# Sixteen conditioning units into the first attention, and output products of one token block into the second

### What does this kernel compute?

```python
mod_lat = jnp.split((act_lat @ ada_w[layer] + ada_b[layer])[:, None, :], 6, axis=-1)
h_lat = modulate(x, g_pre_mix[layer], mod_lat[0], mod_lat[1])
...
x = x + mod_lat[2] * rms_norm(y_lat, g_post_mix[layer])
f_lat = modulate(x, g_pre_ffn[layer], mod_lat[3], mod_lat[4])
...
x = x + mod_lat[5] * f_out
```

### What was edited?

Sixteen of the 24 units of layer 1 leave the rounds of the dense SwiGLU. Eight of them (group 3, in bank 6) stand between the last transposes ahead of the first attention and the turning of the keys; eight (group 4, in bank 7) stand in steps 8 to 15 of the first attention, each between the scores and the turned block, with the turn of group 3 ahead of the first. The turn of group 4 stands among the output products. Group 5 stays in rounds 0 to 7 of the SwiGLU, one unit each. SP loads the units in the new order: eight behind the input projection's weights, then two ahead of each unit of the output projection. The keys are turned into banks 0 and 1. Of the output products of the first attention, units 0 and 1 now take token blocks 0 to 2 first and block 3 afterwards.

In the second attention, block 1's products with units 0, 1 and 2 of the output projection stand in steps 12, 14 and 16, each ahead of the turned block; block 1 uses banks 6 and 7. Behind the attention, block 0 gets units 0 to 2, then, when the last low part is made, unit 3, and block 1 its unit 3.

```diff
-ADA_AFTER = [2, 2, 2, 2] + [1] * 16 + [0, 0]
-ORDER = "a" * 8 + "m" + "a" * 4 + "m" + "aaaam" * 2 + "aaaa" + "m" * 8
+ADA_AFTER = [1] * 8 + [0] * 14
+ORDER = "a" * 8 + "m" + "a" * 4 + "m" + "aaaam" * 2 + "aaaa" + "m" * 4 + "a" * 8 + "aam" * 4
...
-ADA_DONE = [f for f in range(20) if sum(ADA_AFTER[:f + 1]) % 8 == 0]
+ADA_DONE = [7]
...
             for i in range(n + 3):
                 if i < n:
                     scores(i)
+                if step:
+                    step(i)
                 if 2 <= i < n + 2:
                     turn(i - 2)
...
+            for a in range(24, 32):
+                load_ada(sp, a)
             for j in range(4):
+                load_ada(sp, 32 + 2 * j)
+                load_ada(sp, 33 + 2 * j)
                 load_unit(sp, N_ABOUT + j, about[:, 2 * j:2 * j + 2, :])
...
-            att_dve(dve, 0, link, lambda j: vector_low(dve, N_ABOUT + j))
+            def conditioning(i):
+                if i == 4:
+                    rows_copy(dve, 3, 6)
+                if i == 10:
+                    cols_take(dve, 3, 6)
+            att_dve(dve, 0, link, lambda j: vector_low(dve, N_ABOUT + j), conditioning)
+            rows_copy(dve, 4, 7)
+            cols_take(dve, 4, 6)
             vector_low(dve, N_ABOUT + 3)
...
+            pe.wait_ge(s["qk_ready"], 4)
+            for a in range(24, 32):
+                ada(a, 6)
             pe.wait_ge(s["kn_ready"], 1)
+            pe.wait_ge(s["gate_rows"], 1)
             for h in range(4, 6):
                 qk_turn(h)
             pe.wait_ge(s["qk_ready"], 6)
-            att_pe(pe, 0)
+            def conditioning(i):
+                if i == 8:
+                    ada_turn(3, 6)
+                if 8 <= i < 16:
+                    ada(24 + i, 7)
+            att_pe(pe, 0, conditioning)
...
             for j in range(2):
                 unit_ready(pe, N_ABOUT + j)
-                for b in range(NB):
-                    last = about_block(j, b)
-                last.then_inc(unit_used, 1)
+                for b in range(NB - 1):
+                    about_block(j, b)
+                if j == 0:
+                    pe.wait_ge(s["cols_taken"], 4)
+                    ada_turn(4, 6)
+            pe.wait_ge(s["cols_taken"], 5)
+            for j in range(2):
+                about_block(j, NB - 1).then_inc(unit_used, 1)
...
-            att_pe(pe, 1)
-            pe.wait_ge(att[1]["low"], 8)
...
-            for j in range(2):
-                unit_ready(pe, N_MLA + 9 + j)
-                for b in range(LB):
-                    last = wo_block(j, b)
-                last.then_inc(unit_used, 1)
-            for b in range(LB):
-                for j in (2, 3):
-                    if b == 0:
-                        unit_ready(pe, N_MLA + 9 + j)
-                    last = wo_block(j, b)
-                    if b == LB - 1:
-                        last.then_inc(unit_used, 1)
-                if b < LB - 1:
-                    last.then_inc(s["y_done"], 1)
+            def second_block(i):
+                if i in (12, 14, 16):
+                    j = (i - 12) // 2
+                    pe.wait_ge(att[1]["low"], 2 * j + 2)
+                    unit_ready(pe, N_MLA + 9 + j)
+                    wo_block(j, 1)
+            att_pe(pe, 1, second_block)
+            for j in range(3):
+                wo_block(j, 0).then_inc(unit_used, 1)
+            pe.wait_ge(att[1]["low"], 8)
+            unit_ready(pe, N_MLA + 12)
+            wo_block(3, 0).then_inc(s["y_done"], 1)
+            wo_block(3, 1).then_inc(unit_used, 1)
```

More of the change, by code:

```diff
@@ L616, in att_keys, with att_pe @@
             return (0, NTOK) if a == 1 or i < 8 else (SEQ, CTX)
-        def att_pe(pe, a):
+        def att_pe(pe, a, step=None):
             m = att[a]
@@ L708, in att_act, with att_dve @@
                     between(BETWEEN.index(i))
-        def att_dve(dve, a, link, between=None):
+        def att_dve(dve, a, link, between=None, step=None):
             m = att[a]
@@ L837, in _ @@
                     abin_unit(ch, kh)
+            for a in range(24, 32):
+                load_ada(sp, a)
             for j in range(4):
+                load_ada(sp, 32 + 2 * j)
+                load_ada(sp, 33 + 2 * j)
                 load_unit(sp, N_ABOUT + j, about[:, 2 * j:2 * j + 2, :])
-            a = 24
+            a = 40
             for j in range(11):
@@ L1020, in qk_move @@
                 act.wait_ge(s["qk_turned"], h + 1)
-                act.activation(qT[:, h, :] if h < 4 else kT[:, h - 4, :], PS[:, 6 + h % 2, :], ACT.Copy).then_inc(s["qk_ready"], 1)
+                act.activation(qT[:, h, :] if h < 4 else kT[:, h - 4, :], PS[:, 6 + h % 2 if h < 4 else h - 4, :], ACT.Copy).then_inc(s["qk_ready"], 1)
             for h in range(4):
@@ L1119, in _ @@
             act.activation(RTh, RT, ACT.Copy).then_inc(s["rt_high"], 1)
-            norm_act(act, 2, ps_rows, lambda b: y_ready(act, 2, b, N_MLA + 13))
+            norm_act(act, 2, lambda b: ps_rows(3 * b), lambda b: y_ready(act, 2, b, N_MLA + 13))
             pre_act_chunks(act, 3)
@@ L1423, in _ @@
                 if f in ADA_DONE:
-                    rows_copy(dve, 3 + ADA_DONE.index(f), 4)
+                    rows_copy(dve, 5 + ADA_DONE.index(f), 4)
                 if f - 1 in ADA_DONE:
-                    cols_take(dve, 3 + ADA_DONE.index(f - 1), 7)
+                    cols_take(dve, 5 + ADA_DONE.index(f - 1), 7)
             def hidden_low(f):
@@ L1501, in _ @@
             dve.tensor_tensor(RTl, RT, RTh.bitcast(F32), ALU.subtract).then_inc(s["rt_ready"], 1)
-            norm_dve(dve, 2, ps_rows, lambda b: GGm, link)
+            norm_dve(dve, 2, lambda b: ps_rows(3 * b), lambda b: GGm, link)
             pre_dve_chunks(dve, 3)
@@ L1897, in qk_turn @@
                     t = Q[:, b, h * P:(h + 1) * P] if h < 4 else KV[:, b, (h - 4) * P:(h - 3) * P]
-                    last = pe.transpose(PS[:, 6 + h % 2, b * P:(b + 1) * P], t, ident)
+                    last = pe.transpose(PS[:, 6 + h % 2 if h < 4 else h - 4, b * P:(b + 1) * P], t, ident)
                 last.then_inc(s["qk_turned"], 1)
@@ L1971, in _ @@
                 if f - 1 in ADA_DONE:
-                    ada_turn(3 + ADA_DONE.index(f - 1), 7)
+                    ada_turn(5 + ADA_DONE.index(f - 1), 7)
             pe.wait_ge(s["cols_taken"], 6)
@@ L2086, in wo_block @@
                     kk = 2 * j + k
-                    last = row_products(2 * b, wh[:, k, :], wl[:, k, :], och[:, kk, b * P:(b + 1) * P], ocl[:, kk, b * P:(b + 1) * P],
+                    last = row_products(6 * b, wh[:, k, :], wl[:, k, :], och[:, kk, b * P:(b + 1) * P], ocl[:, kk, b * P:(b + 1) * P],
                                         kk == 0, kk == KD - 1)
                 return last
-            for j in range(2):
-                unit_ready(pe, N_MLA + 9 + j)
-                for b in range(LB):
-                    last = wo_block(j, b)
-                last.then_inc(unit_used, 1)
-            for b in range(LB):
-                for j in (2, 3):
-                    if b == 0:
-                        unit_ready(pe, N_MLA + 9 + j)
-                    last = wo_block(j, b)
-                    if b == LB - 1:
-                        last.then_inc(unit_used, 1)
-                if b < LB - 1:
-                    last.then_inc(s["y_done"], 1)
+            def second_block(i):
[11 more added lines that the diff above has]
+            wo_block(3, 1).then_inc(unit_used, 1)
             pre_pe(pe, 3)
```

### What does the profiler show before the change?

The page is one execution under the profiler, slowest core; times in us unless marked ns, Lnnn a source line. Parts: engine busy times, 40 slices in busy tenths (PEclk is TensorE's granted clock), DMA queues, the critical chain, the costliest instruction groups (busy, mean ns, idle before and its releaser), DMA issues.

```text
span 1854.7 us, 21716 instructions
## 1 busy us (share of the span) xinstructions
PE 1708.6 (92%) x8938; PEld 1176.6 (63%) x8939; DVE 781.3 (42%) x942; ACT 663.0 (36%) x719; POOL 283.2 (15%) x104
## 2 busy tenths in 40 slices
PE   5998789999999988897899999999999999999995
PEld 2575467777777877646756566656656557666662
DVE  3257432222223346153754445644455535444343
ACT  4223433221122243443443433533434533333341
POOL 0100011100011021001312222212212211111110
PEclk8998799999999988898899999999999999999998
DMA  9770223544443123112599999999999999899990
GB/s 382 282 274 1 91 68 117 206 164 173 182 182 108 63 80 114 46 46 81 198 380 409 409 399 367 405 409 409 399 369 410 409 404 393 316 337 360 355 332 24
DMA packets 157910, 470.64 MB, mean 254 GB/s; under 512 B 8457, under 2 KB 34034, under 8 KB 151154
## 3 DMA queue, kind: packets, MB, share of 16 engines
q1 hardware_dynamic: 154610, 463.28, 66.2%
q10 hardware_dynamic: 3200, 5.96, 0.9%
HBM read 468.13 MB, written 1.07 MB: 253 GB/s over the span
## 4 chain that ended last, share of the span: by engine, by line
PE 73%; DMA 8%; DVE 7%; ACT 5%; POOL 3%; issue 2%; SPq 1%; DVEq 0%; ACTq 0%
PE PS L322 15%; PE PS L323 14%; PE PS L324 14%; PE PS L2216 7%; DMA raw<-in_moe_w_in_dram 4%; ACT high L294 3%; POOL low L303 3%; PE PS L2390 3%; PE PS L2231 3%; DVE low L303 2%; PE PS L1825 2%; DMA ah_behind<-in_moe_w_in_dram 2%; PE PS L2151 2%; PE PS L2152 2%; PE PS L2153 2%
## 5 line engine op out<-in xcount | busy, mean ns | idle before, releaser
L303 DVE TENSOR_TENSOR low<-raw,high 128x2048 fp32r<-128x2048 f32 (+3 forms) x171 | 353.0, 2072 | 388.5 <-ACT high L294 388.5
L294 ACT ACTIVATE high<-raw 128x2048 fp32r<-128x2048 f32 (+2 forms) x171 | 322.8, 1892 | 408.0 <-PE PS L324 242.8
L322 PE MATMUL PS<-high,ah 128*128 128x512 f32 (+2 forms) x918 | 368.0, 401 | 29.4 <-DVE low L303 11.9
L323 PE MATMUL PS<-low,ah 128*128 128x512 f32 (+2 forms) x918 | 358.0, 390 | 0.0
L324 PE MATMUL PS<-high,al 128*128 128x512 f32 (+2 forms) x918 | 357.1, 389 | 0.0
L303 POOL TENSOR_TENSOR low<-raw,high 128x1024 fp32r<-128x1024 f32 (+2 forms) x56 | 184.5, 3295 | 1111.9 <-ACT high L294 1097.2
L322 PEld LDWEIGHTS PS<-high,ah 128*128 128x128 f32 x918 | 174.1, 190 | 107.4 <-issue 32.4
L324 PEld LDWEIGHTS PS<-high,al 128*128 128x128 f32 x918 | 174.3, 190 | 36.0
L323 PEld LDWEIGHTS PS<-low,ah 128*128 128x128 f32 x918 | 174.5, 190 | 31.8
L322 PE MATMUL PS<-ah,high 128*128 128x512 f32 (+1 forms) x392 | 153.7, 392 | 2.5 <-issue 2.5
L323 PE MATMUL PS<-al,high 128*128 128x512 f32 (+1 forms) x392 | 151.1, 385 | 0.0
(11 more groups left out here) (360 smaller groups left out, 1792.3 us busy)
## 6 DMA issues: line engine op xcount, KB each, us to landing
raw<-in_moe_w_in_dram SPq DMA_DIRECT2D x150, 1024.0 KB, 14.0
raw<-in_moe_w_out_dram SPq DMA_DIRECT2D x75, 1024.0 KB, 11.0
raw<-in_ada_w_dram SPq DMA_DIRECT2D x48, 1024.0 KB, 7.5
X<-in_moe_w_in_dram SPq DMA_DIRECT2D x28, 1024.0 KB, 14.0
ah_behind<-in_moe_w_in_dram SPq DMA_DIRECT2D x25, 1024.0 KB, 13.7
raw<-in_ffn_w_in_dram SPq DMA_DIRECT2D x22, 1024.0 KB, 5.1
al_behind<-in_moe_w_in_dram SPq DMA_DIRECT2D x21, 1024.0 KB, 14.1
al_behind<-in_moe_w_out_dram SPq DMA_DIRECT2D x16, 1024.0 KB, 11.2
```

Of the source, the lines that this page charges most:

```text
L294: act.activation(high[n % SPL][:, 0:width], buf[:, 0:width], ACT.Copy).then_inc(high_made, 1)
L303: eng.tensor_tensor(low[n % SPL][:, c0:c1], buf[:, c0:c1], high[n % SPL][:, c0:c1].bitcast(F32), ALU.subtract).then_inc(low_made[n % SPL], 1)
L322: pe.matmul(o, sh, mh, start=start, stop=False)
L323: pe.matmul(o, sh, ml, start=False, stop=False)
```

### How long did it take before?

| | us |
|---|---|
| median of 3 runs (1855.43 to 1861.6) | 1857.51 |
| the profiled execution, its own time | 1856.46 |
| its span, from the first to the last instruction | 1854.7 |
| PE busy in it | 1708.6 (92%) |
| DVE busy | 781.3 (42%) |
| ACT busy | 663.0 (36%) |
| POOL busy | 283.2 (15%) |
| mean granted clock of TensorE, as a share of the full one | 0.961 |

### What was predicted before the run?

TensorE, busy for 92% of the span, was taken as the bound. Part 1 (-19.0 + 0.5 + 2.7 + 0.5 + 0.4 = -14.9) and part 2 (-8.1) gave -23.0 from 1856.46: 1833.5, median 1834.5 us, range 1827.5 to 1847.5.

### Faster or slower?

Faster: a run takes 1.5% less time than it did.

The changed kernel takes **1826.24 us** (median of 4 runs, 1825.76 to 1831.37) against 1857.38 of the kernel before: a ratio of 0.9845, with an interval of 0.9824 to 0.9866. The profiled execution is the slowest of the four, 1831.37, with a span of 1829.6. The direction and the large terms came as forecast; the price of the first attention did not, nor did that of the second.

What follows compares the result with a forecast made beforehand.

Steps and rivals of the forecast that it cites:

- The rounds: Dense SwiGLU: with sixteen units and two of three turns gone, the stage shortens one for one, -19.0 us.
- rounds that do not shrink: Rival, dense SwiGLU: something keeps a round at 12.1, only pairs and turns give 4.4 instead of 19.0; 1849 us, chance 0.05.
- The units ahead of the keys: First attention: eight units delay TensorE 1.9 us, the higher clock returns 0.9 in transposes, some 0.5 in scores; net +0.5.
- The bank's copy in step 4: First attention, step 4: DVE's bank copy sits between two peaks on the loop through ACT, +0.5 us, between 0 and 1.4.
- the two terms: First attention: the units ahead of the keys, +0.5 us, and DVE's bank copy in step 4, +0.5 us.
- Steps 8 to 15: First attention: units 32 to 34 and the turn are mostly uncovered, units 35 to 39 fall into waits; +2.7 us.
- The output products: Behind the first attention: one turn more among the output products, +0.4 us.
- Part 2: Second attention: three blocks leave, -8.2, a wait goes, -0.9, the added products cost +1.0; sum -8.1 us.
- The lower end of -9.1: Second attention: the best case of its range, all moved products covered, -9.1 us.
- The low clock: Rival, first attention: TensorE's clock stays low, a unit costs 1.98 us; 1847.5 us, chance 0.13.
- Nothing covered: Rival, both attentions: each moved unit and block lies on their path, +0.9 us, so 1858; chance 0.05.
- The ring: Rival, first attention: late unit loads hold up TensorE and all engines, +29 us, so 1863.5; chance 0.05.

Runs made afterwards that it cites:

- E8: The changed kernel run once more, with nothing altered: 1827.72 us, ratio 0.9845 to the kernel before.
- E3: Kernel before plus 16 unread stand-in units in the first attention, eight ahead of the keys, one in each of steps 8 to 15: 1854.67 us, ratio 0.9993.
- E1: Changed kernel with the second attention as before, so only the sixteen conditioning units move: 1836.0 us, ratio 0.9889 to the kernel before.
- E2: Kernel before with only the second attention's output products moved as in the change: 1846.07 us, ratio 0.9935.
- E4: Kernel before with block 1's products with units 0 to 2 made additionally, unread, in steps 12, 14 and 16 of the second attention: 1858.62 us, ratio 1.0007.
- E6: Kernel before plus eight unread stand-in units, one in each of steps 8 to 15 of the first attention: 1855.31 us, run once, only its trace read.
- E9: Kernel before plus 16 unread stand-in units, two in each of steps 8 to 15; trace only: 36.34 us from step 8's first score to first output product.
- E7: Changed kernel with the last two of the eight units put behind the keys' turn instead of ahead of it: 1827.32 us, ratio 0.9834 to the kernel before.
- E5: Kernel before plus eight unread stand-in units in the gap ahead of the keys alone: 1856.73 us, run once, only its trace read.

### Why was the prediction right, and where it was off?

The direction, the place of both gains and the size of the largest one came as reasoned; the median came out 1.3 us below the range, and E8's repetition of the same kernel, 1827.72, just inside it. (By its own terms the lower end is 1827.4, not 1827.5.)

**The rounds: -19.0 forecast, -19.10, -19.08 and -19.11 measured.** Prices by distance of starts, from rows of the same kernel, and the whole of the stage busy: that was enough. The rival of rounds that do not shrink falls.

**The units ahead of the keys: +0.5 forecast.** The keys' turn was to come 1.9 later and came 2.38 later. The units were cheaper (0.9 each); what was mis-sized was the last transfer. The chain that ended last in the changed kernel shows it, 6.41 us instead of the 4.8 of the earlier trace rows:

```profile
166.94 0.02 issue
166.96 6.41 DMA raw<-in_ada_w_dram
173.37 0.04 issue
173.41 1.07 PE PS L1842 x8
```

The 4.8 belonged to a stretch with few transfers; here six such loads and two of the output projection's were issued within 9 us, from 166.1 on, with the DMA engines at 1.02 behind it, and the six took 8.9 in the median. The other side was too small as well: 0.9 was to come back in the transposes, and 0.82 came between turn and scores; 0.5 was to come back in the scores, and up to step 8 it was 17.62 - 15.93 = 1.7 by E3 (1.2 to 2.0 against the other kernels with the empty gap). The bank's copy in step 4 took its 0.5: 192.66 - 176.24 = 16.42 against E3's 15.93. Together with that copy, step 8 begins 29.53 us behind the last transposes (29.38 in E1), against 28.67 to 29.49, in the median 28.95, in the five kernels with an empty gap (the kernel before, E2, E4, E6, E9): about +0.5, where the two terms said +1.0.

**Steps 8 to 15: +2.7 forecast, +1.1 measured for the units, and -0.9 to +1.1 in all.** This is the step that failed. I counted a unit as covered only by the wait of its own step, 0.65 each. The price up to the first split is right in kind: the split comes 200.17 - 192.66 = 7.51 us after step 8's first score, before 6.47, so +1.04. But unit 34 stands behind the block that this split follows, so it was not on the path, and a unit was cheaper by rows than by the price of a round (1.00 for 1.22), though the turn was dearer (0.53 for 0.40). And behind the split TensorE is no longer on the chain, which I had seen in the waits and not drawn the consequence from: a delay there is taken up by waits of later steps. The half from step 8's first score to the first output product, cut at the first split and at the last-but-one turned block, by the chains:

| | to the split | to that block | to the first output product | sum |
|---|---|---|---|---|
| kernel before | 6.47 | 22.06 | 6.39 | 34.92 |
| E6, a unit per step | 7.15 | 22.07 | 5.45 | 34.67 |
| E9, two per step | 8.79 | 22.08 | 5.47 | 36.34 |
| changed kernel | 7.51 | 22.16 | 6.39 | 36.06 |
| E8, the same again | 7.50 | 22.17 | 4.35 | 34.02 |
| E1 | 7.51 | 22.16 | 5.45 | 35.12 |
| E7 | 7.51 | 22.18 | 5.66 | 35.35 |

The units are paid in the first column alone. The second is the same with none, one or two of them per step; its 0.10 more is DVE's taking of the columns. What parts the runs with the change is the third: there TensorE is on the chain again, and its last two groups of products with the values ran at one level or the other. The changed kernel's first profile (split, then TensorE), then E8:

```profile
200.17 1.81 ACT high L294
...
222.33 0.44 PE L642 MATMUL PS<-K,work 128*128 128x128 f32 x2 [1.68 <-DVE work L728]
222.74 2.07 PE L655 MATMUL PS<-work 128*128 128x256 f32 x4
225.71 2.07 PE L655 MATMUL PS<-work 128*128 128x256 f32 x4 [0.47 <-ACT work L695]
```

```profile
220.31 1.13 PE L655 MATMUL PS<-work 128*128 128x256 f32 x4
222.19 1.13 PE L655 MATMUL PS<-work 128*128 128x256 f32 x4 [0.53 <-ACT work L695]
```

So the clock gave back 0 to 2.0 us at this end, by the run; why two runs of one kernel differ there is open. E8's window up to that end, the clock (0.92, in the first profile 0.79) the third column from the right:

```profile
202.20:224.20 22.00, 14.02 (x70) 6.88 (x70) 12.74 (x32) 10.02 (x24) 0.80 (x1) 0.92 0.95 354
```

**The output products: +0.4 forecast, +0.9 measured.** Where the clock is 1.00 in their first 12 us, the stretch takes 52.65 to 52.67 with the change (E1, E7, E8) and 51.73 to 51.75 without (E3 to E6, E9). Where it is lower there (0.83 in the kernel before, 0.76 in E2, 0.82 in the changed kernel's first profile) it takes 1.9 to 2.8 us more.

**Part 2: -8.1 forecast, -9.45 measured.** The three blocks gave 8.08 for 8.2. The attention was to be 1.0 longer and 0.9 shorter by the wait; it became shorter by 1.37. By E4 the 8.2 us of products cost -0.07 instead of +1.0; the term that was off is that of cover: the waits gave 4.4 of their 5.4, the value products 1.8 as forecast, and the remaining 2 are put down to what else had run at half clock there (three turned blocks took 1.00 to 1.11 us before and take 0.60 to 0.66 now). The lower end of -9.1 was drawn too tight.

**The rivals.** The low clock fell: a unit took 0.9 to 1.0, and a single one, in step 14, ran at the lower level (1.94 busy). "Nothing covered" fell by E3 and E4. The ring came nearest: TensorE did wait for two conditioning units, 2.0 us. But its reckoning was wrong: between 160 and 230 us 12 such loads took 7.9 us in the median, nearly the 8.2 from which I had got +29, and after these two no unit waited. The loads overlap: at the 386 to 421 GB/s of the two windows one such unit passes, by estimate, in 2.5 to 2.7 us.

The Trainium skill's rule (TensorE: Matmul & The Clock Gate, section "HAM oscillation — how this bites in real kernels"), that pauses between bursts of matmuls bring half clock back each time, is borne out by E3 and E6: with the gap filled the window behind it shows 1.00, with the gap empty 0.50, by one edit.

**The sum.** By measured terms: -19.1, +0.75 for the whole first attention (the medians of 65.59, 63.50 and 64.50 with the change and of 64.09, 63.75 and 63.55 without), +0.9, -9.45: -26.9, so 1829.6 against the profiled 1856.46 and 1830.5 against the median of the kernel before, in the interval of the measured ratio (1824.7 to 1832.5). The 4 us from there to the median are not settled. That filled kernels more often keep the clock up in the output products (all but one of eight, against one of three) would give 1 to 2 of them; it is argued from few runs. The rest is no larger than what a start or the experts' stretch scatters by.

### What carries over to other kernels?

Before a moved instruction is priced, find in the chain of waits which engine holds the stage: where ACT and DVE do, work for TensorE is covered by all its waits in the rest of the stage, not only by the wait next to it, and by what its own work gains if the fuller engine keeps the clock up, as in E9, where 14.8 us of units cost 1.4. What stands ahead of the point where the other engines take over is paid. Fill the longest idle stretch ahead of a dense one first: what the clock gives back behind it may be more than the filler costs. Price a load by the latency of a stretch as crowded as the new one will be, and a row of overlapping loads by bytes over bandwidth.

### What did the runs show of the hardware?

Work on TensorE that nobody needs can shorten a stage: E5's eight units that nobody reads made the first attention 2.9 us shorter than in the kernel before (61.22 for 64.09; 63.75 and 63.55 in E2 and E4, which have that attention as before). A unit of four matmuls in column groups costs 0.88 in a row of eight (7.08 for 64 instructions, E3), 1.00 between products of the attention, and 1.22 between products of a round. And the clock at a stage's end is not fixed by the kernel: at the first attention's end the changed kernel showed 0.79 once and 0.92 once. At the second attention's end it was 0.69 in five kernels and 1.00 in E1, with the same instructions there. A small thing beside: in the norm behind the output products DVE's scaling of a 128x128 block takes 2.04 us where it starts during POOL's addition (2.41 us), and ends 0.1 us behind it; in the other blocks it takes 0.29, in the kernel before and in the changed one.
